# Fourth head's query weights in the first norm's rows, and the second tile's copy of these rows spread by TensorE

**Profiler page.** One profiled execution on the slowest core, in us unless ns is written; L12 is line 12 of the kernel. 1 busy time (PEld: TensorE's weight loads), 2 busy tenths in 40 slices (PEclk: granted clock), 3 DMA queues, 4 the chain that ended last, 5 costly groups with the idle time before them and its releaser, 6 DMA issues.

```text
span 783.3 us, 10147 instructions
## 1 busy us (share of the span) xinstructions
PE 558.9 (71%) x3336; PEld 463.9 (59%) x3336; DVE 543.2 (69%) x1394; ACT 456.9 (58%) x818; POOL 283.8 (36%) x271
## 2 busy tenths in 40 slices
PE   9999999998978696647463648355564545565695
PEld 5485596876878696546353637355464545464542
DVE  1788479899935858485858486858576767667445
ACT  0244238877765767566666657575656656565633
POOL 0000014445524253535353535444444434344420
PEclk9999999999999898867777767776766887767799
DMA  8994029999999999999999999999999999999993
GB/s 316 387 394 173 27 80 388 422 420 421 420 418 421 422 420 420 420 422 422 421 421 422 419 422 421 421 422 420 422 421 422 422 422 422 423 422 422 422 419 138
DMA packets 49970, 301.09 MB, mean 384 GB/s; under 512 B 5237, under 2 KB 5893, under 8 KB 16521
## 3 DMA queue, kind: packets, MB, share of 16 engines
q0 software_dynamic: 37296, 268.45, 82.6%
q1 hardware_dynamic: 11448, 28.25, 9.6%
q10 hardware_dynamic: 1184, 3.88, 1.3%
HBM read 299.50 MB, written 1.06 MB: 384 GB/s over the span
## 4 chain that ended last, share of the span: by engine, by line
DMA 51%; PE 20%; DVE 15%; issue 7%; ACT 4%; POOL 1%; DVEq 0%; another core or an unknown queue 0%; POOLq 0%; ACTq 0%
DMA arena<-in_expert_uv,expert 47%; PE bank L544 7%; PE bank L725 4%; DMA arena<-in_expert_uv,last_rows 3%; PE bank L688 3%; DVE arena L1672 3%; PE bank L568 2%; ACT arena L1110 2%; PE bank L669 1%; POOL arena L504 1%; DVE big L1374 1%; ACT weight L1100 1%; DMA arena<-in_w_idx 1%; PE bank L536 1%; DVE score L1657 1%
## 5 line engine op out<-in xcount | busy, mean ns | idle before, releaser
L725 PE MATMUL bank<-ident,arena 128*128 128x128 f32 x1920 | 305.7, 331 | 211.2 <-ACT arena L1110 210.6
L504 POOL DMA_INDIRECT arena<-in_expert_uv,expert x253 | 275.6, 1089 | 462.4 <-PE bank L725 222.1
L725 PEld LDWEIGHTS bank<-ident,arena 128*128 128x128 f32 x1920 | 284.0, 175 | 234.7 <-ACT arena L1110 230.1
L1672 DVE SCALAR_TENSOR_TENSOR arena<-x_sb,arena 128x1024 f32<-128x1024 f32 x256 | 307.0, 1224 | 163.1 <-DMA arena<-in_expert_uv,expert 146.4
L1110 ACT ACTIVATE arena<-arena,weight 128x1024 f32<-128x1024 f32 x240 | 257.0, 1138 | 2.2
L1095 ACT ACTIVATE gelu<-dots 128x4 f32<-128x4 f32 (+2 forms) x80 | 16.3, 204 | 212.7 <-DVE arena L1672 207.0
L1100 ACT ACTIVATE weight<-gelu,gate 128x1 f32<-128x1 f32 x256 | 56.4, 285 | 3.6
L544 PE MATMUL bank<-arena,x_t 128*128 128x512 f32 (+1 forms) x128 | 53.0, 567 | 0.5 <-DMA arena<-in_w_idx 0.5
L544 PEld LDWEIGHTS bank<-arena,x_t 128*128 128x128 f32 x128 | 24.6, 198 | 23.0 <-issue 20.4
L754 PE MATMUL bank<-arena,mid 128*128 128x512 f32 x64 | 29.1, 600 | 2.5 <-ACT mid L1107 1.7
L669 PE MATMUL bank<-arena,big 128*128 128x512 f32 x64 | 28.5, 592 | 0.0
(11 more groups left out here) (248 smaller groups left out, 549.0 us busy)
## 6 DMA issues: line engine op xcount, KB each, us to landing
arena<-in_w_in SPq DMA_DIRECT2D x5, 2048.0 KB, 19.7
arena<-in_w_out SPq DMA_DIRECT2D x2, 2048.0 KB, 19.5
arena<-in_expert_uv,expert POOLq DMA_INDIRECT x253
wq_homes<-in_peer_wq SPq DMA_DIRECT2D x2, 1024.0 KB, 20.9
mix<-in_peer_wq SPq DMA_DIRECT2D x2, 1024.0 KB, 10.6
big<-in_peer_wq SPq DMA_DIRECT2D x2, 1024.0 KB, 4.7
x_sb<-in_w_q ACTq DMA_DIRECT2D x1, 1024.0 KB, 9.8
ln_gb<-in_w_q ACTq DMA_DIRECT2D x1, 1024.0 KB, 12.0
```

The source lines that it names most:

```text
L504: pool.indirect_dma_start(out=arena[:, slot * SLOT:(slot + 1) * SLOT], out_offset=None, in_=expert_uv, in_offset=bass.IndirectOffsetOnAxis ...
L725: last = mm(banks[2 * tile + k // 4][:, (k % 4) * P:(k % 4 + 1) * P], lhsT=arena[:, at + k * P:at + (k + 1) * P], rhs=ident[:, :], is_tran ...
L1672: ins = stt(rows, x_rows[:, bass.ds(tile * D_MODEL, D_MODEL)], 1.0, rows, ALU.mult, ALU.mult, accum_out=dots[:, parity, j:j + 1])
```

**Timings so far.**

- median of 3 runs: 785.29 us (785.28 to 785.91)
- profiled execution: 785.06 us, its span 783.3 us
- busy in the span: PE 558.9 us (71%), DVE 543.2 (69%), ACT 456.9 (58%), POOL 283.8 (36%)
- mean granted TensorE clock: 0.842 of full speed
- DMA: 301.09 MB, mean 384 GB/s over the span; gathers (q0) 268.45 MB
- chain that ended last: DMA 51%, PE 20%, DVE 15%, issue 7%, ACT 4%

**Computes.**

```python
def layer_norm(x, g, b):
    mu = jnp.mean(x, -1, keepdims=True)
    var = jnp.mean(jnp.square(x - mu), -1, keepdims=True)
    return (x - mu) * lax.rsqrt(var + LN_EPS) * g + b

def peer(h, wq, k1, k2, u, v):                 # h: 256 x 1024, wq: 1024 x 2048
    q = (xt @ wq).reshape(ntok, 8, 2, 128)     # 8 heads, 2 sides
    s1 = einsum('nhd,kd->nhk', q[:, :, 0], k1)
    s2 = einsum('nhd,kd->nhk', q[:, :, 1], k2)
    ...                                        # top 16 of each side, top 16 of the 256 pairs
    act = gelu(einsum('td,tkd->tk', xb, u[ib])) * gate
    return einsum('tk,tkd->td', act, v[ib])

h = layer_norm(DEEPNORM_ALPHA * x + token_mix(x, ...), ln1_g, ln1_b)
out = layer_norm(DEEPNORM_ALPHA * h + peer(h, ...), ln2_g, ln2_b)
```

**Patch.** Head 3's query weights are loaded whole into the tensor of the first norm's rows, `ln_rows`, once tile 0's normalised rows are written (`h_ready` at 2). Tile 1's norm reads another copy of the rows, `ln1_again`, in slot 3 of `arena`: the two vectors are loaded as 16 short rows into scratch in slot 2 (8 KB in all), TensorE spreads each over the 128 partitions by 16 matmuls in four parts, and ScalarE copies the four banks out. Heads 4 and 7 get other places; head 4's first half is loaded where the first half of head 3 was. Slot 2's first gather now waits for the last of these matmuls, slot 3's for tile 1's normalised rows.

```diff
--- before.py
+++ after.py
@@ -67,7 +67,8 @@
     jobs += [("T_qk", 0, 1), ("T_qk", 1, 1)] + logits[1][0:2] + [("T_h", 0, 0), ("T_h", 0, 1), ("proj_xbc", 1, 0)] + logits[1][2:4]
     jobs += [("first_q",), ("peer_q", 0, 0), ("first_scores",), ("key_scores", 0, 0), ("proj_xbc", 1, 1), ("proj_z", 1)] + sums[1]
     jobs += [("T_b",), ("proj_v", 1), ("peer_q", 0, 1), ("key_scores", 0, 1), ("state",)] + probs[1] + [("peer_q", 0, 2), ("pv", 1), ("cb", 1), ("T_xs", 1), ("y_off",)]
-    jobs += [("key_scores", 0, 2), ("T_attn", 1), ("y_diag", 1), ("out", 1, 0), ("out", 1, 1), ("T_y", 1), ("peer_q", 0, 3), ("key_scores", 0, 3)]
+    jobs += [("key_scores", 0, 2), ("T_attn", 1), ("y_diag", 1), ("out", 1, 0), ("out", 1, 1), ("T_y", 1)]
+    jobs += [("ln1", part) for part in range(4)] + [("peer_q", 0, 3), ("key_scores", 0, 3)]
     jobs += [("T_h", 1, 0), ("T_h", 1, 1), ("peer_q", 1, 0), ("peer_q", 1, 1), ("key_scores", 1, 0), ("peer_q", 1, 2), ("key_scores", 1, 1)]
     jobs += [("peer_q", 1, 3), ("key_scores", 1, 2), ("key_scores", 1, 3)]
     for h in range(4, PEER_HEADS):
@@ -158,6 +159,8 @@
         y_ssd = view(arena, at + 3072, SSD_HEADS, 64)
         b_nat = view(arena, at + 3584, GROUPS, P)
         freqs = view(arena, at + 3840, HALF_FREQS)
+        ln1_rows = view(arena, at + 1408, P)
+        ln1_again = view(arena, 3 * SLOT, 2, D_MODEL)
         assert at + 3840 + HALF_FREQS <= SCRATCH + 2 * CHUNK
 
         x_rows = sb("x_sb", TILES * D_MODEL)
@@ -245,6 +248,7 @@
         angles_in, keys_in, ln1_in, ln2_in = (sem(n) for n in ("angles_and_rows_in", "keys_in", "ln1_in", "ln2_in"))
         warm_ready = sem("warm_ready")
         ln2_ready = sem("ln2_ready")
+        ln1_rows_in, ln1_again_ready = sem("ln1_rows_in"), sem("ln1_again_ready")
         consts_ready, ident_step = sem("consts_ready"), sem("ident_step")
         vec_step, searches = sem("vec_step"), sem("searches")
         turns_ready, rope_ready = sem("turns_ready"), sem("rope_ready")
@@ -261,7 +265,7 @@
         xs_ready, b_nat_ready, xdt_ready, state_ready = (sem(n) for n in ("xs_ready", "b_nat_ready", "xdt_ready", "state_ready"))
         attn_ready, attn_t_ready = sem("attn_ready"), sem("attn_t_ready")
         rms_arg_ready, rms_ready, y_ready, y_t_ready = (sem(n) for n in ("rms_arg_ready", "rms_ready", "y_ready", "y_t_ready"))
-        var_ready, std_ready, h_ready, ln1_done = (sem(n) for n in ("var_ready", "std_ready", "h_ready", "ln1_done"))
+        var_ready, std_ready, h_ready = (sem(n) for n in ("var_ready", "std_ready", "h_ready"))
         h_t_ready, peer_q_ready, scores_ready = (sem(n) for n in ("h_t_ready", "peer_q_ready", "scores_ready"))
         first_side_taken, first_experts = sem("first_side_taken"), sem("first_experts")
         experts_ready, best_ready, gate_exp_ready, gate_ready = (sem(n) for n in ("experts_ready", "best_ready", "gate_exp_ready", "gate_ready"))
@@ -315,13 +319,17 @@
 
         def head_weights(h):
 
-            if h % 4 == 0:
+            if h == 0:
                 return [view(mix, 1024, KT, 2 * P)]
+            if h == 4:
+                return [view(wq_homes, 2 * KT * P, KT // 2, 2 * P), view(mix, 1024, KT // 2, 2 * P)]
             if h % 4 == 1:
                 return [view(big, 0, KT, 2 * P)]
             if h % 4 == 2:
                 return [view(wq_homes, 0, KT, 2 * P)]
-            return [view(wq_homes, 2 * KT * P, KT // 2, 2 * P), view(arena, 3 * SLOT, KT // 2, 2 * P)]
+            if h == 3:
+                return [view(ln_rows, 0, KT, 2 * P)]
+            return [view(mix, 2048, KT // 2, 2 * P), view(wq_homes, 2 * KT * P, KT // 2, 2 * P)]
 
         def head_row(h, k):
 
@@ -411,6 +419,8 @@
             sp.dma_start(freqs, cast_rows(row_vectors[0:HALF_FREQS])).then_inc(angles_in, 16)
             sp.dma_start(heads_in[:, :], cast_rows(row_vectors[HALF_FREQS:])).then_inc(angles_in, 16)
             sp.dma_start(keys_taps[:, :], keys_and_taps).then_inc(keys_in, 16)
+            for n, source in enumerate((ln1_g, ln1_b)):
+                sp.dma_start(ln1_rows[8 * n:8 * n + 8, :], source.rearrange("(a b) -> a b", a=8)).then_inc(ln1_rows_in, 16)
             sp.wait_ge(idx_in[len(IDX_PARTS) - 1], 32)
             for name in ("k", "xbc0", "xbc1", "v", "z"):
                 load_chunk(name, w_rows, columns[name])
@@ -424,7 +434,7 @@
             wait_job(sp, ("proj_k", 1))
             load_chunk("out0", w_out_rows, 0)
             load_head(2)
-            load_part(3, 0)
+            load_part(4, 0)
 
             wait_job(sp, ("idx_dot", 1, 3))
             sp.wait_ge(rel_used, TILES)
@@ -435,11 +445,16 @@
 
             wait_job(sp, ("logits", 1, 3))
             load_head(1)
-            wait_job(sp, ("T_y", 1))
-            load_part(3, 1)
-            for h in range(4, PEER_HEADS):
+            sp.wait_ge(h_ready, 2)
+            load_head(3)
+            wait_job(sp, ("peer_q", 1, 0))
+            load_part(4, 1)
+            for h in (5, 6):
                 wait_job(sp, ("peer_q", 1, h - 4))
                 load_head(h)
+            load_part(7, 0)
+            wait_job(sp, ("peer_q", 1, 4))
+            load_part(7, 1)
 
             sp.wait_ge(y_ready, TILES)
             for n, source in enumerate((ln2_g, ln2_b)):
@@ -469,7 +484,7 @@
                       allow_small_or_imprecise_dtypes=True).then_inc(consts_ready, 1)
 
 
-            last_readers = {0: ("pv", 1), 2: ("T_y", 1), 3: ("peer_q", 1, 7), 5: ("proj_v", 1),
+            last_readers = {0: ("pv", 1), 2: ("ln1", 3), 5: ("proj_v", 1),
                             6: ("out", 1, 1), 7: ("out", 1, 1), 8: ("out", 1, 0), 9: ("out", 1, 0),
                             11: ("proj_xbc", 1, 0), 13: ("proj_xbc", 1, 1), 15: ("proj_z", 1)}
 
@@ -492,6 +507,9 @@
                         elif slot == 1:
 
                             pool.wait_ge(conv_ready, 2 * TILES)
+                        elif slot == 3:
+
+                            pool.wait_ge(h_ready, 2 * TILES)
                         elif slot in HALVES_READ:
 
                             pool.wait_ge(half_weights_read, HALVES_READ[slot])
@@ -757,6 +775,17 @@
                             last.then_inc(half_back[half], 1)
                     if j < SLOTS - 1:
                         last.then_inc(slot_used, 1)
+
+            def spread_ln1(part):
+
+                job = ("ln1", part)
+                pe.wait_ge(ln1_rows_in, 2 * 16)
+                wait_bank(pe, job)
+                for n in range(4):
+                    row = 4 * part + n
+                    last = mm(bank(job)[:, n * P:(n + 1) * P], lhsT=ident[0:16, row:row + 1].broadcast_to([16, P]),
+                              rhs=ln1_rows[0:16, :], start=True, stop=True)
+                last.then_inc(full(job), 1)
 
             def spread_ln2(part):
 
@@ -866,8 +895,12 @@
             project_out(1, 1, ATTN)
             transposed_y(1)
             sum_group(0, 7)
+            spread_ln1(0)
+            spread_ln1(1)
             project_out(1, 0, SSD)
             sum_group(1, 0)
+            spread_ln1(2)
+            spread_ln1(3)
             project_out(1, 1, SSD)
             sum_group(1, 1)
             sum_group(1, 2)
@@ -1117,11 +1150,19 @@
                     run(sum_t[:, 4 * half:4 * half + 4, :], banks[2 * t + half][:, :].rearrange("p (a b) -> p a b", a=4),
                         ACT.Copy).then_inc(sum_copied[half], 1)
 
+            def take_ln1(part):
+
+                job = ("ln1", part)
+                wait_job(act, job)
+                run(ln1_again[:, part // 2, (part % 2) * 512:(part % 2 + 1) * 512], bank(job)[:, :], ACT.Copy).then_inc(free(job), 1)
+                act.wait_ge(free(job), use(job))
+                act.sem_inc(ln1_again_ready, 1)
+
             def take_ln2(part):
 
                 job = ("ln2", part)
                 wait_job(act, job)
-                act.wait_ge(ln1_done, 1)
+                wait_job(act, ("peer_q", 1, 3))
                 run(ln_rows[:, part * 512:(part + 1) * 512], bank(job)[:, :], ACT.Copy).then_inc(free(job), 1)
                 act.wait_ge(free(job), use(job))
                 act.sem_inc(ln2_ready, 1)
@@ -1201,7 +1242,11 @@
             root_of_squares(1)
             weigh_slots(0, 0, 7)
             take_mixed("T_y", 4, y_t_ready, 1)
+            take_ln1(0)
+            take_ln1(1)
             weigh_slots(1, 1, 0)
+            take_ln1(2)
+            take_ln1(3)
             weigh_slots(1, 1, 1)
             exp_gate(act, 2)
             weigh_slots(1, 1, 2)
@@ -1494,23 +1539,25 @@
                 dve.wait_ge(half_back[half], 1 + 2 * t)
                 link(nc.vector.bn_stats(stats[:, 6 * half:6 * half + 6], banks[SUM_BACK + half][:, :]))
 
-            def centre(t, summed=False):
+            def centre(t, summed=False, rows=ln_gb):
 
                 link(nc.vector.bn_aggr(moments[:, :], stats[:, :]))
                 ts(rstd[:, :], moments[:, 1:2], LN_EPS, None, ALU.add).then_inc(var_ready, 1)
+                if rows is ln1_again:
```

(12 more changed lines are left out.)

**Effect.** Slower: a run takes 0.87% more time than it did.

| | kernel before | changed kernel |
|---|---|---|
| median | 785.29 us (784.58 to 786.25, 6 runs) | 792.13 us (790.65 to 793.51, 6 runs) |
| ratio | | 1.0087, 95% interval 1.0076 to 1.0097 |
| profiled execution, span | 785.06 us, 783.3 us | 793.51 us, 791.4 us |
| mean granted TensorE clock | 0.842 | 0.846 |
| mean DMA rate over the span | 384 GB/s | 380 GB/s |

The changed kernel is slower by 6.8 us; a gain of 2.2 us was forecast. The page of the profile already shows where: its DMA rate in 40 slices of the changed kernel.

A forecast was written before the change was run, and what follows sets the result against it. The prediction took the kernel to be bound by its DMA from the first gather on. From 785.3 us it took 2.5 us for the moved weights and added 0.3 us for delay: 783.1 us, range 782.2 to 785.7.

The forecast's parts named there:

- The kernel is bound by its DMA from the first gather on: From the first gather at 113.88 us: DMA at 421 GB/s between 250 and 750 us, each megabyte there moving the end.
- One block of 1.049 MB of weights leaves the full stretch for an idle one: Head 3's load moves ahead of the first gather, where the DMA idles from 110 to 113.8 us: 2.49 us saved.
- The added work costs 1.8 us of TensorE: Ahead of sum group (1, 1): sixteen matmuls, 1.8 us, and four ScalarE copies of 0.60 us delay a gather about 2 us.
- The gathers in hand at 183.8 us: 26 of 28 issued gathers moved; 5 us in hand, 3.7 after the change, just covers 2 us delay plus 1.5 until data.
- The waits between the engines stay small: Around the new copies, before the gather at 183.91 us: about 2 us of delay, with 0.3 us taken off the gain.
- The way to the other side: Waits around the new copies reach 7 us, DMA dry for 5 us, end 787.8 us; slower by over 0.2%: chance 0.08.

**Why the prediction was wrong.**

The forecast was 783.1 us, faster; the changed kernel took 792.13 us (ratio 1.0087, 1.0076 to 1.0097). The main cause is a wait for a PSUM bank, one of the buffers that TensorE's matmuls write to, that the change brings in. The fourth of the new matmul groups gets, by the rotation of the banks, the one that still holds the first half of tile 1's output projection, and VectorE reads that out only at 185.9 us. TensorE stands idle for 3.53 us, runs at half clock after it, and reaches the sum group that frees the next slots 21.39 us after the last sum group ahead of the new work; before, it was 10.37 us. That is 11.0 us of delay. Only some 5 us of gathers were in hand, so the DMA, which sets the end of this kernel, moved nothing from 190 to 196 us. The same changed kernel with only another bank for that group took 786.28 us, 5.8 us less; the kernel before with only a wait for that bank, and nothing else of the change, went from 785.07 to 792.08 us.

The steps one by one:

- **The kernel is bound by its DMA from the first gather on, so time follows bytes.** Right. In every run the rate from 250 to 750 us was 421 GB/s, and what a kernel did not move in the 20 us around the hold-up came back as time at that rate, within about 1 us.
- **One block of 1.049 MB of weights leaves the full stretch for an idle one: 2.49 us saved.** Right. The block lands before the gathers (336 and 110 GB/s where 205 and 0 stood), and with the spreading left out the kernel took 782.92 us against 785.07, 2.15 us less.
- **The added work costs 1.8 us of TensorE and puts the sum group off by about 2 us.** This step failed in size: both terms were put at less than half of what they are. The 1.8 us came from "32 matmuls in 3.57 us", but a plain float32 matmul call shows as two instructions in the trace. The sixteen new calls are 32 instructions, about 4 us in two stretches of 16. With the bank wait taken away the sum group still came 14.70 us after the last one ahead of the new work, for 10.37 us without the spreading: 4.3 us late and not 2. So even in a free bank the spreading costs at least what the moved weights gain: 786.28 us against 782.92 without it, 3.4 us. A faster kernel was not to be had even without the bank wait.
- **The gathers in hand at 183.8 us, 5 us before and 3.7 us after, cover the delay.** The reserve was read well: the changed kernel had moved 392 GB/s x 70 us = 27.4 MB by then, 26.2 gathers of 28, about 4.5 us in hand, and ran dry shortly before 189 us. But 3.7 us against 2 us of delay and 1.5 us until data flow left a margin of 0.2 us, so the 4.3 us of delay of the spreading alone already went past it.
- **The waits between the engines stay small; 0.3 us taken off.** This is the step that failed most, and it decided the outcome: the 0.3 us stand against 3.5 us of idle time and 3.0 us of half clock behind it. The way to the other side was named (waits of 7 us, the DMA dry for 5 us, 787.8 us), as the unlikely one, without asking which bank each new job gets and who frees it. The list of bank users answers that without a run: six banks in rotation, the fourth new job is the sixth after the first half of the projection. The step also missed the clock: 8 projection instructions took 5.71 us at 0.50 after the idle time, for 3.70 us at 1.00 just before.

"Independent matmul groups should rotate through different PSUM banks", says the Trainium skill (Perfetto Trace Analysis, section Matmuls), so that emptying one overlaps the next group. The trace agrees with the purpose: in the bank of the transposed y, which ScalarE had given back at 172.1 us, the fourth group began without a wait; in the one that VectorE gave back at 185.9 us it began after 3.53 us of idle time. It also shows the limit of rotating by age alone: the oldest bank was the one whose reader came last, and the third oldest was free.

How the delay divides can be read from the timelines. Between the two sum groups the changed kernel takes 6.7 us more than the same kernel with another bank for the fourth group: 3.5 us are the idle time, 1.0 us the fourth group's eight instructions at half clock (1.97 us to the start of the projection, as long as sixteen took before) and 2.0 us the projection (5.55 us to the start of the sum group for 3.54). ScalarE had the slots of this sum group scaled at 191.8 us, before TensorE reached it at 193.58 us, so it held nothing here.

What stays open: no run keeps the clock up through the idle time, so the two shares were not tested apart. Giving the fourth group another bank also moved the later jobs to other banks; the kernel before with only the added wait moves no bank and loses 7.0 us all the same.

**What to carry to other kernels.**

Where a queue of transfers sets the end, price an added piece of work by the release of the next buffer, not by its own length: it is free only while the transfers in hand outlast the delay, and moving traffic out of that stretch shortens this time. Before putting a job into a rotation of buffers, list whose buffer it gets and when the reader of that one comes in its own engine's order; an engine that does not set the kernel's time can still be the one that gives a buffer back late. When a matmul is priced by a count from the trace, check how many instructions one call of the source makes. When two traces are compared, count from an event that both have just before the change: two executions can lie a microsecond apart by then, here 113.40 and 114.47 us for the first gather.

**What the runs showed of the hardware.**

A plain float32 matmul appears as two instructions: the 16 calls of a query projection are 32 rows in 3.57 us, 0.223 us a call of 128 columns, while the float32 transposes of a sum group are one each, 16 in 1.75 us, 0.109 us. "True FP32: 4 passes through PE array", says the Trainium skill (FP8 and Floating Point Precision, section TensorE Precision Notes). Four times 128 columns at 2.4 GHz would be 0.213 us, an estimate by that page; the trace agrees with its 0.223 us.

The new matmuls with 16 rows instead of 128 were no faster: 16 instructions took 1.97 us to the start of the next job (174.03 to 176.00 us), 0.123 us each, against 0.112 us each in the query projection.

The clock fell after gaps in TensorE's work and came back only with a delay. After 3.53 us without work it stood at 0.50 from 186 to about 192 us, through work that left no gap; after 6.91 us the eight instructions of the projection took 6.45 us for 3.60. A gap of just over 3 us went either way. In the kernel before the clock was 0.50 behind it:

```profile
187.16 3.03 PE L725 MATMUL bank<-ident,arena 128*128 128x128 f32 x16 [3.11 <-ACT arena L1110]
188.00:190.00 2.00, 2.00 (x12) 0.50 1.02 426
```

The DMA ran at 426 GB/s there, so this half clock cost no transfers. In the changed kernel without the spreading the clock stayed at 1.00 from 180 to 200 us:

```profile
187.75 2.13 PE L741 MATMUL bank<-ident,arena 128*128 128x128 f32 x16 [3.12 <-ACT arena L1137]
180.00:200.00 20.00, 12.40 (x12) 1.00 1.02 422
```
